# Output and down projections with tokens on partitions in a hybrid decoder block

## What was changed

The output and the down projection are turned round: 128 tokens are now the stationary operand and 512 columns of the weights the moving one (`product_rows`), so a result has tokens on partitions and fills four banks. The weights are packed to match (`wide_units`). Square sums come from ScalarE's `accum_out` along the row, a norm's scale is one number per partition, and the post-norm gains are rows spread over all partitions. The residual is formed with tokens on partitions from `x_rows`, and PE transposes it for the up projection (`turn`). The scale of the pre-MLP norm is spread by four matmuls of ones with a diagonal matrix. The second half of the last output block and the last two down blocks are computed token tile by token tile (`row_products`), and each tile's norm, residual and hand-on or store can start when its tile is finished. GpSimd's subtractions and additions go to VectorE. "main" and "side" both serve as product banks. The calls of `product` elsewhere only name their banks anew.

```diff
+        H2_ORDER = [(t, c) for t in range(2) for c in range(4)] + [
+            (2, 0), (2, 1), (3, 0), (2, 2), (3, 1), (2, 3), (3, 2), (3, 3)]
+        def out_banks(i):
+            return main if i % 2 else side
+        def up_banks(h):
+            return main if h % 2 else side
+        def down_banks(h, m):
+            return up_banks(h + m + 1)
...
+            for t in range(TT_N):
+                for c in range(4):
+                    sp.wait_ge(out_ready, 4 * t + c + 1)
+                    r = slice(c * T, c * T + T)
+                    sp.dma_start(out[t][:, r], Y[:, t, r]).then_inc(out_stored, 16)
+            sp.wait_ge(out_stored, 16 * 4 * TT_N)
...
+            load_gain(0)
+            for t in range(3):
+                load_x(t)
+            for b in range(1, 4):
+                pool.wait_ge(bank_read, B_OUT + b)
+                load_gain(b)
+            pool.wait_ge(turned, 4)
+            pool.wait_ge(x1_stored[0], 16)
+            load_x(3)
+            pool.wait_ge(unit_done, U_UP)
+            pool.dma_start(X10[:], x1_dram[0]).then_inc(x1_again, 16)
...
+            def squares(b):
+                for t in range(TT_N):
+                    act.wait_ge(unit_done, U_OUT + 8 * b + 8)
+                    if b >= 1:
+                        act.wait_ge(sq_ready, 4 * b - 3 + t)
+                    nc.scalar.activation(JUNK[:, t], out_banks(b)[:, t], ACT.Square, accum_out=SSQ[:, t, b:b + 1]
+                                         ).then_inc(sq_ready, 1)
+            def row_scale(t):
+                if t < TT_N - 1:
+                    act.wait_ge(row_done, t + 1)
+                else:
+                    act.wait_ge(unit_done, U_UP)
+                act.wait_ge(sq_ready, 9 + t)
+                nc.scalar.activation(JUNK[:, t], out_banks(3)[:, t], ACT.Square, accum_out=SSQ[:, t, 3:4]
+                                     ).then_inc(sq_ready, 1)
+                act.wait_ge(sq_ready, 12 + t + 1)
+                act.wait_ge(fb_ready, 1)
+                nc.scalar.activation(ROW[:, 1, t:t + 1], SSQ[:, t, 3:4], ACT.Sqrt, bias=ROW[:, 0, t:t + 1],
+                                     scale=1.0 / D).then_inc(row_std, 1)
+            def h2_hi(t, c):
+                act.wait_ge(turned, 4 * t + c + 1)
+                for k in range(4 * c, 4 * c + 4):
+                    ins = nc.scalar.activation(HH2[:, t, k], side[:, c, (k % 4) * P:(k % 4) * P + P], ACT.Copy,
+                                               scale=GAIN[:, 2, k:k + 1])
+                ins.then_inc(h2h_ready, 1)
+            def store_x1(t):
+                act.wait_ge(x1_ready, 4 * t + 4)
+                act.dma_start(x1_dram[t], XR[:, t % 3]).then_inc(x1_stored[t], 16)
+            def x1_squares(t, x1_count):
+                if x1_count:
+                    act.wait_ge(x1sq_ready, x1_count)
+                nc.scalar.activation(HH2F[:], X10[:] if t == 0 else XR[:, t % 3], ACT.Square,
+                                     accum_out=ROW[:, 2, t:t + 1]).then_inc(x1sq_ready, 1)
+            for j in range(28):
                 unit(U_OUT, j)
                 if j == 1:
                     branch(7, 8)
-                if j == 5:
-                    squares(B_OUT + 1)
-            with act.Fori(1, 4) as i:
-                for j in range(8):
-                    unit(U_OUT, j, i, 8)
-                    if j == 1:
-                        squares(i * 2 + B_OUT)
-                    if j == 5:
-                        squares(i * 2 + B_OUT + 1)
+                if j in (10, 18, 26):
+                    squares(j // 8 - 1)
+            for j in range(28, 32):
+                unit(U_OUT, j)
...
+            row_scale(0)
+            store_x1(0)
+            row_scale(1)
+            for c in range(4):
+                h2_hi(0, c)
+            store_x1(1)
+            row_scale(2)
+            for c in range(4):
+                h2_hi(1, c)
             unit(U_UP, 0)
-            unit(U_UP, 1)
-            def last_squares(n, tiles, blocks):
-                for t in range(2):
-                    if t == 0:
-                        act.wait_ge(last_tile, n + 1)
-                    else:
-                        act.wait_ge(bank_read, blocks)
-                    nc.scalar.activation(SQ[:, 1, t], tiles[:, KT - 2 + t], ACT.Square).then_inc(last_sq, 1)
-            last_squares(0, Z, B_UP)
-            act.wait_ge(stat_done, 2)
-            nc.scalar.activation(RSTD[:], side[:, 3], ACT.Sqrt, bias=COLS[:, EPS_C:EPS_C + 1],
+            store_x1(2)
+            row_scale(3)
+            for t, c in H2_ORDER[8:]:
+                h2_hi(t, c)
+                if (t, c) in ((3, 0), (3, 1), (3, 2)):
+                    unit(U_UP, c + 1)
+            store_x1(3)
...
+            act.wait_ge(bank_read, B_TAIL + 2)
+            for t in range(TT_N):
+                if t:
+                    act.wait_ge(fsq_ready, t)
+                nc.scalar.activation(JUNK2[:], ACC[:, t, 0:2 * T], ACT.Square, accum_out=ROW[:, 4, t:t + 1]
+                                     ).then_inc(fsq_ready, 1)
+            for t in range(TT_N):
+                for m in range(2):
+                    act.wait_ge(row_sum, 2 * t + m + 1)
+                    act.wait_ge(fsq_ready, TT_N + 2 * t + m)
+                    nc.scalar.activation(JUNK2[:, 0:T], ACC[:, t, (2 + m) * T:(3 + m) * T], ACT.Square,
+                                         accum_out=ROW[:, 5 + m, t:t + 1]).then_inc(fsq_ready, 1)
+                act.wait_ge(fsq_ready, TT_N + 2 * t + 2)
+                act.wait_ge(fb_ready, 2 + t)
+                nc.scalar.activation(ROW[:, 7, t:t + 1], ROW[:, 6, t:t + 1], ACT.Sqrt, bias=ROW[:, 4, t:t + 1],
+                                     scale=1.0 / D).then_inc(fstd_ready, 1)
...
+            def mixed(b):
+                for t in range(TT_N):
+                    v.wait_ge(sq_ready, 4 * b + t + 1)
+                    v.wait_ge(g1_landed, 16 * (b + 1))
+                    ins = tt(Z[:, t, b * T:b * T + T], out_banks(b)[:, t], G1C[:], ALU.mult)
+                link_to(ins, bank_read, B_OUT + b + 1)
...
+            def mixed_row(t):
+                v.wait_ge(sq_ready, 12 + t + 1)
+                v.wait_ge(g1_landed, 16 * 4)
+                ins = tt(Z[:, t, 3 * T:4 * T], out_banks(3)[:, t], G1C[:], ALU.mult)
+                if t < TT_N - 1:
+                    link(ins)
+                else:
+                    link_to(ins, bank_read, B_UP)
+            def row_rstd(t):
+                v.wait_ge(row_std, t + 1)
+                link(nc.vector.reciprocal(ROW[:, 1, t:t + 1], ROW[:, 1, t:t + 1]))
+                v.wait_ge(xr_landed[t], 16)
+            def residual(t, c):
+                r = slice(c * T, c * T + T)
+                stt(out=XR[:, t % 3, r], in0=Z[:, t, r], scalar=ROW[:, 1, t:t + 1], in1=XR[:, t % 3, r],
+                    op0=ALU.mult, op1=ALU.add).then_inc(x1_ready, 1)
+            def h2_lo(t, c):
+                v.wait_ge(h2h_ready, H2_ORDER.index((t, c)) + 1)
+                v.wait_ge(x1_ready, 4 * t + c + 1)
+                for k in range(4 * c, 4 * c + 4):
+                    ins = stt(out=HL2[:, t, k], in0=side[:, c, (k % 4) * P:(k % 4) * P + P],
+                              scalar=GAIN[:, 2, k:k + 1], in1=HH2[:, t, k].bitcast(F32),
+                              op0=ALU.mult, op1=ALU.subtract)
+                ins.then_inc(h2l_ready, 1)
+            for t in range(3):
+                mixed_row(t)
+                row_rstd(t)
+                for c in range(4):
+                    residual(t, c)
+                if t >= 1:
+                    for c in range(4):
+                        h2_lo(t - 1, c)
             unit(U_UP, 0)
+            mixed_row(3)
+            h2_lo(2, 0)
+            row_rstd(3)
+            residual(3, 0)
+            h2_lo(2, 1)
+            residual(3, 1)
+            h2_lo(3, 0)
             unit(U_UP, 1)
...
+            def down(m, b, end, h, first=False):
                 v.wait_ge(unit_done, end)
...
+                for t in (0, 2):
+                    o, ps = ACC[:, t:t + 2, m * T:m * T + T], down_banks(h, m)[:, t:t + 2]
+                    if first:
+                        ins = nc.vector.tensor_copy(o, ps)
+                    else:
+                        ins = tt(o, ps, o, ALU.add)
+                link_to(ins, bank_read, b + 1)
...
+            v.wait_ge(g3_landed, 16)
+            for t in range(TT_N):
+                tt(Y[:, t, 0:2 * T], ACC[:, t, 0:2 * T], G3[:, 0:2 * T], ALU.mult)
+            v.wait_ge(fsq_ready, TT_N)
+            link(ts(ROW[:, 4], ROW[:, 4], 1.0 / D, EPS, ALU.mult, ALU.add))
+            v.wait_ge(x1_back, 16 * TT_N)
+            for t in range(TT_N):
+                for m in range(2):
+                    r = slice((2 + m) * T, (3 + m) * T)
+                    v.wait_ge(tail_done, 2 * t + m + 1)
+                    link_to(tt(ACC[:, t, r], down_banks(LAST_H, 2 + m)[:, t], ACC[:, t, r], ALU.add),
```

(230 more changed lines are left out.)

262 lines of the change are left out of this document (73 added, 189 removed).

## The computation

```python
x = x + rms_norm(mixed, norm_mix_post)      # mixed = (g_attn*y_attn + g_ssm*y_ssm) @ w_out  [2048 x 2048]
h2 = rms_norm(x, norm_mlp_pre)
a = relu(h2 @ w_up)                         # [2048 x 8192]
x = x + rms_norm((a * a) @ w_down, norm_mlp_post)   # [8192 x 2048]
```

## Baseline

| | before |
|---|---|
| median of 3 runs (lowest to highest) | 2595.93 us (2595.38 to 2596.93) |
| the profiled execution's own time, and its span | 2594.04 us, 2592.4 us |
| PE busy | 2508.3 us (97%) |
| VectorE (DVE) busy | 1350.9 us (52%) |
| ScalarE (ACT) busy | 690.5 us (27%) |
| GpSimd (POOL) busy | 218.9 us (8%) |
| share of PE in the chain that ended last | 90% |

### Its profile

One profiled execution on the slowest core, in us unless ns is written; L12 is line 12 of the kernel. 1 busy time (PEld: TensorE's weight loads), 2 busy tenths in 40 slices (PEclk: granted clock), 3 DMA queues, 4 the chain that ended last, 5 costly groups with the idle time before them and its releaser, 6 DMA issues.

```text
span 2592.4 us, 30238 instructions
## 1 busy us (share of the span) xinstructions
PE 2508.3 (97%) x11543; PEld 2037.6 (79%) x11543; DVE 1350.9 (52%) x1597; ACT 690.5 (27%) x858; POOL 218.9 (8%) x319
## 2 busy tenths in 40 slices
PE   8989999999999999979999999999999999999994
PEld 6766788888788888857888888888888888888883
DVE  8857488888434443357433444344434443444347
ACT  5226332323322222234221222122212221222121
POOL 1130234340000000011000000000000000000002
PEclk9999999999999999989999999999999999999997
DMA  5451345453334453223333323222232233223341
GB/s 203 104 174 45 94 138 167 130 167 122 130 97 134 145 189 108 94 97 101 98 98 98 97 97 97 97 97 93 94 104 97 89 97 105 97 89 97 105 146 65
DMA packets 85349, 291.47 MB, mean 112 GB/s; under 512 B 11264, under 2 KB 11312, under 8 KB 85280
## 3 DMA queue, kind: packets, MB, share of 16 engines
q1 hardware_dynamic: 63936, 232.81, 27.6%
q0 software_dynamic: 9408, 32.50, 3.9%
q10 hardware_dynamic: 11936, 25.22, 3.1%
HBM read 261.06 MB, written 23.13 MB: 110 GB/s over the span
## 4 chain that ended last, share of the span: by engine, by line
PE 90%; DVE 6%; DMA 2%; ACT 1%; issue 1%; POOL 1%; ACTq 0%; DVEq 0%; POOLq 0%
PE main L1442 29%; PE main L1444 29%; PE main L1443 29%; DMA b_scratch<-b_even_lo 1%; DVE mlp_acc L1419 1%; PE side L1507 1%; PE side L1496 1%; DMA coef_by_channel<-coef_scratch 1%; DVE w_lo L790 1%; PE side L1517 1%; PE side L1578 1%; DMA x<-x_t 1%; DVE softmax_max L1024 0%; DVE square_sum L814 0%; DVE mixed L1310 0%
## 5 line engine op out<-in xcount | busy, mean ns | idle before, releaser
L790 DVE TENSOR_TENSOR w_lo<-w_raw,w_hi 128x1024 fp32r<-128x1024 f32 x436 | 542.0, 1254 | 354.8 <-ACT w_hi L469 329.4
L469 ACT ACTIVATE w_hi<-w_raw 128x1024 fp32r<-128x1024 f32 x436 | 451.8, 1055 | 918.4 <-PE main L1444 890.5
L1442 PE MATMUL main<-m_hi,w_hi 128*128 128x512 f32 x1280 | 501.4, 392 | 20.0 <-POOL m_lo L446 19.9
L1443 PE MATMUL main<-m_lo,w_hi 128*128 128x512 f32 x1280 | 500.8, 391 | 0.0
L1444 PE MATMUL main<-m_hi,w_lo 128*128 128x512 f32 x1280 | 500.4, 391 | 0.0
L1442 PE MATMUL main<-a_hi,w_hi 128*128 128x512 f32 x1024 | 398.3, 389 | 0.0
L1443 PE MATMUL main<-a_lo,w_hi 128*128 128x512 f32 x1024 | 398.3, 389 | 0.0
L1444 PE MATMUL main<-a_hi,w_lo 128*128 128x512 f32 x1024 | 398.3, 389 | 0.0
L1442 PE MATMUL main<-h_hi,w_hi 128*128 128x512 f32 x800 | 321.6, 402 | 13.3 <-DVE h_lo L808 8.6
L1444 PE MATMUL main<-h_hi,w_lo 128*128 128x512 f32 x800 | 313.9, 392 | 0.0
L1443 PE MATMUL main<-h_lo,w_hi 128*128 128x512 f32 x800 | 313.4, 392 | 0.0
(11 more groups left out here) (279 smaller groups left out, 2030.4 us busy)
## 6 DMA issues: line engine op xcount, KB each, us to landing
w_raw<-wstream SPq DMA_DIRECT2D x436, 512.0 KB, 3.5
gate_scratch<-gate_stage ACTq DMA_DIRECT2D x16, 512.0 KB, 3.3
b_weights<-b_scratch ACTq DMA_DIRECT2D x32, 192.0 KB, 3.8
u_rows<-u_hi_lo ACTq DMA_DIRECT2D x96, 64.0 KB, 3.7
x<-x_t POOLq DMA_DIRECT2D x8, 512.0 KB, 6.1
gate_attn<-gate_scratch POOLq DMA_DIRECT2D x8, 512.0 KB, 3.7
gate_ssm<-gate_scratch POOLq DMA_DIRECT2D x8, 512.0 KB, 4.4
x<-x_t POOLq DMA_DIRECT2D x4, 1024.0 KB, 9.1
```

The costliest lines, as they stand in the source:

```text
L469: nc.scalar.activation(WH[:, s], RAW[:, s], ACT.Copy).then_inc(hi_ready, 1)
L790: tt(WL[:, s], RAW[:, s], WH[:, s].bitcast(F32), ALU.subtract).then_inc(lo_ready, 1)
L1442: mm(o, wh, xh[:, k0 + k], start=first and k == 0, stop=False)
L1443: mm(o, wh, xl[:, k0 + k], start=False, stop=False)
```

## Forecast, written ahead of the run

It took PE to bound the rewritten part, never idle at 226 ns a matmul, with gains only in two gaps: 2595.9 - 10 - 19 is about 2567 us, range 2556 to 2583.

## On the chip

The kernel now needs 1.2% less time.

The changed kernel takes 2562.65 us (median of 4 runs, 2561.69 to 2567.72) against 2595.65 us before (4 runs, 2594.45 to 2596.93). The ratio is 0.9877, 95% interval 0.9863 to 0.9890: 33 us faster.

The account below looks back on a forecast made before the run.

Parts of the forecast that it names:

- Steady loop between the two gaps: Steady matmul loop: 24 fp32r matmuls of 512 columns a weight unit and as many weight loads stay, so no change.
- The feared way to a slower kernel: Up products: four-piece operand reads make each of 3072 matmuls 20 ns longer, adding 61 us, 2628 us; slower given 0.05.
- Gap between projection and MLP: Between output projection and MLP: three of four token tiles overlap the norm, VectorE becomes the limit; gain 10 us.
- The loss of before: Projection to MLP, old kernel: 28 us lost from 1129.6 to 1170 us, some at half clock.
- The loss of after: Projection to MLP, changed kernel: 14 us lost before the first up unit, and about 4 us to the clock.
- the first up unit would start as soon as VectorE had its data: Start of MLP: first up unit about 36 us after the first row tile began, against 21.7 us of matmuls.
- The work of a tile there: Norm before MLP: 128-column VectorE operation about 0.29 us, 16 take 4.7 us; a tile costs 8.4 us with small steps.
- The clock: Between projection and MLP: PE's clock should sag again, costing about 4 us.
- Tail: After the last weight matmul: about 37.5 us before, 18 us after the change; gain 19 us.
- the last store: Kernel end: 3 us for it, after VectorE's work on the four tiles.
- The start: Kernel end: VectorE is free for the tiles about 10 us after the row-wise products begin.

## Afterwards

### Why the prediction was right, and which of its terms were wrong

**The main cause.** The prediction was 29 us less, 10 between the output projection and the MLP and 19 at the end, nothing elsewhere: 2567 us. The kernel became 33 us faster (2595.65 to 2562.65 us), mainly because the last output block and the last two down blocks are finished token tile by token tile. With those blocks computed whole again, and all else of the change kept, the kernel took 2588.37 us, 7 us less than before. In the traces of these kernels the overlap is worth 17 us between projection and MLP and 7.6 us after the last matmul, less 1.4 us ahead of it; the medians give 25.7 us for it in all. The new layout alone costs 7.5 us at the first place and gives 16.1 us at the second.

**Steady loop between the two gaps: nothing expected, nothing found.** 460 matmuls took 104.00 us before and after. The feared way to a slower kernel, dearer matmuls because the up products read four separate pieces of 128 columns, did not happen: from the first down unit to the last weight matmul 1305.4 us before, 1306.8 after, and 1305.4 again with the down blocks whole. The 1.4 us appear only where the last two down blocks are computed tile by tile; 1.1 of them are a wait of PE there for the low part of a weight unit (w_lo), which stands behind an addition and another w_lo in VectorE's order.

**Gap between projection and MLP: 10 us expected, 9.6 measured, by luck: two errors cancel.** The loss of before was put at 28 us, from a stretch that ended at 1170 us. From the start of the projection to the first down unit lie 48 units of 24 matmuls, at 226.1 ns each (104.00 us over 460) 260.5 us; 293.9 us were taken, so 33.4 were lost. The gap ran on past the end of that stretch: the next 10 us held 34 matmuls, where full flow gives 44, which is 2.3 of the 5.4 us that were missed. The loss of after was put at 18 us (14 of gap, 4 of clock) and was 23.8. There the step that failed is that the first up unit would start as soon as VectorE had its data. That was about right for the data (36 us after the last half block began, 34.5 measured), but PE takes its instructions in order, and turns that waited for a later piece stood ahead of the unit. It started at 42.0 us, and the gap was 20.3 us instead of 14. With one of the last two turns placed after each of the first two up units it started at 34.6, and 6.0 us came back between projection and first down unit.

**The work of a tile there.** 0.29 us for a 128-column pass of VectorE was an estimate from 1024 and 512 columns; 64 of them took 17.4 us, 0.27 each. That VectorE would be the limit is borne out: it was busy 15.60 us out of 15.90 in the gap, and PE's waits there were for it. Why the layout by itself loses here is not shown by a run of its own, but the rows fit one account: subtractions that GpSimd made before (PE waited 19.9 us for them) are now VectorE's, 17.4 us of them beside 11.2 us of residual passes, where before VectorE had eight rounds of 1.41 + 1.23 us, 21 us.

**The clock.** About 4 us were foreseen for a sag of PE's clock after the gap; between the first up unit's start and the first down unit 90.0 us were taken for 16 units worth 86.8, which leaves 3.2 us for the clock and the four small matmuls that spread the scale.

**Tail: 19 us expected, 23.7 measured.** The prediction had VectorE begin about 10 us after the first row-wise product, then need 6.8 us for each of four tiles and 3 for the last store, less the matmuls beside it. The mechanism was right and two sizes were off. A tile takes VectorE 6.2 us (the first adds start at 2538.47, 2544.68, 2550.90 and 2557.10 us) and not 6.8, which is 2.4 us over four; the row-wise matmuls took 23.1 us instead of 21.7, a wait for w_lo among them, which shortens the tail by moving its beginning and gains nothing. The start (9.6 us) and the last store (2.7 us) were close.

**What the layout gives at the end**, 16.1 us, which the prediction did not take apart, has three pieces in the traces. With the last two down blocks computed whole, the first scaled pass starts 2.4 us after the last weight matmul instead of 9.2 us (2563.72 against 2554.49, starts), which is 6.8 us: no matmul with ones over squares, and a reciprocal of one column, 0.16 us, in place of a row of 512:

```profile
2560.34 3.35 DVE L1415 RECIPROCAL rstd<-rstd 128x512 f32<-128x512 f32 x1 [2.93 <-ACT rstd L766]
```

GpSimd's adds beside VectorE had cost 4.9 us, as the kernel before showed when VectorE made them all. The rest is 4.4 us. From the first scaled pass on VectorE then had 20.8 us of work in the old layout and 16.7 in the new one, where a scaled pass also adds the residual and the gain of three quarters of the columns has been multiplied in ahead of time; no run takes these two apart.

### What to carry to other kernels

Where a norm needs the whole of a product, order the last blocks so that rows of the result finish one after another, and check the layout and the ordering as two changes: here the layout alone gave 7 of 33 us and lost at one of its two places. On an engine that works in order, look at what stands ahead of the first useful instruction, not only at when its data are ready. Measure a gap by the distance between two marks well outside it, less the units in between, since its edges run on longer than a window suggests.

### What the runs showed of the hardware

- VectorE and GpSimd delay each other. Six passes of 128x512 beside two GpSimd adds took 8.23 us, at 0.70 us each alone 4.2. Where GpSimd came first, in the kernel before, VectorE bore the delay:

```profile
1144.97 2.37 POOL L446 TENSOR_TENSOR m_lo<-mlp_input,m_hi 128x1024 fp32r<-128x1024 f32 x1 [0.23 <-ACT m_hi L705]
1145.87 2.56 DVE L790 TENSOR_TENSOR w_lo<-w_raw,w_hi 128x1024 fp32r<-128x1024 f32 x1 [3.57 <-ACT w_hi L469]
```

  The w_lo takes 1.22 us alone. It overlapped GpSimd's subtraction by 1.47 us and took 1.34 longer, while that took 2.37 us, against 2.35 for one with VectorE idle. Later both are held up: two such subtractions from 1164.99 us on took 5.57 us in a row, beside two scaled passes and an add of VectorE that took 6.8 us instead of 2.6. The Trainium skill, "SBUF — State Buffer", section "Who interferes with whom", says that a VectorE instruction with two SBUF inputs contends with a GpSimd instruction that reads SBUF, and that the shared port pair is an exclusive lock; all operations here have such inputs, and a w_lo that makes next to no progress during the overlap agrees with that. Taking GpSimd's adds away altogether made the kernel 3.5 us faster.
- A few turns do not hold the clock. From 1144 to 1150 us of the changed kernel PE only turned two quarters of a tile, busy for 1.77 us, and was granted 0.63 of full clock on average. The first up matmuls, from 1155 us, came 0.43 us apart instead of 0.226, the lower of the two levels (1.2 GHz instead of 2.4), until about 1159 us (the second number of a matmul's line is its duration in us):

```profile
1144.00:1150.00 6.00, 1.77 (x8) 1.14 (x8) 5.77 (x16) 4.82 (x14) 0.00 (x0) 0.63 0.30 94
...
1157.27 0.63 PE L1520 MATMUL main<-h_hi,w_lo 128*128 128x512 f32 x1
1157.70 0.63 PE L1518 MATMUL main<-h_hi,w_hi 128*128 128x512 f32 x1
...
1159.57 0.39 PE L1520 MATMUL main<-h_hi,w_lo 128*128 128x512 f32 x1
1159.80 0.39 PE L1518 MATMUL main<-h_hi,w_hi 128*128 128x512 f32 x1
```

- Turning a tile is cheap while PE is busy: 16 transposes of 128x128 floats took 1.91 us in a row, 0.12 us each, though one alone is recorded with 0.27:

```profile
1123.89 1.91 PE L1743 MATMUL side<-ident,x_rows 128*128 128x128 f32 x16
```
